# Weight transfers of four rows of two experts instead of two rows of four, and the down product moved between the halves of the up product

**Profiler page.** How to read it: one execution, slowest core, us unless ns; L and a number is a source line. 1 busy time by engine, 2 the same in 40 slices (tenths; PEclk the granted TensorE clock), 3 DMA queues, 4 the chain that set the end, 5 groups by cost and what they waited for, 6 DMA issues and landing times.

```text
span 693.8 us, 6566 instructions
## 1 busy us (share of the span) xinstructions
PE 517.7 (75%) x2683; PEld 246.9 (36%) x2683; DVE 198.5 (29%) x332; ACT 62.3 (9%) x130; POOL 12.9 (2%) x56
## 2 busy tenths in 40 slices
PE   2999999999997995774585668548755956775664
PEld 0454788548455441520161134106102501520121
DVE  1055546993855322112021111201021120102012
ACT  3040001110141000000010000000000100001002
POOL 3020000000001000000000000000000000000000
PEclk9979999996999999898899669788988976898697
DMA  9999895896396999999999999999999999999992
GB/s 305 389 312 386 314 314 202 286 341 229 145 363 242 358 409 409 365 409 410 363 413 409 410 392 411 410 407 386 410 410 379 411 409 410 397 410 409 358 400 102
DMA packets 77904, 247.93 MB, mean 357 GB/s; under 512 B 5667, under 2 KB 5691, under 8 KB 77886
## 3 DMA queue, kind: packets, MB, share of 16 engines
q1 hardware_dynamic: 77886, 247.68, 92.2%
HBM read 246.63 MB, written 1.05 MB: 357 GB/s over the span
## 4 chain that ended last, share of the span: by engine, by line
DMA 47%; PE 36%; SPq 13%; DVE 2%; issue 1%; ACT 1%; DVEq 0%; ACTq 0%
DMA late_gate<-in_expert_w_down 24%; DMA ring<-in_expert_w_gate 18%; PE ps L551 8%; PE ps L564 6%; SPq L433 5%; SPq L436 5%; PE ps L750 4%; PE ps L651 4%; PE ps L771 3%; PE ps L541 2%; DMA ring<-in_ada_w 2%; DMA arena<-in_expert_w_down 2%; PE ps L526 2%; PE ps L737 1%; SPq L445 1%
## 5 line engine op out<-in xcount | busy, mean ns | idle before, releaser
L750 PE MATMUL ps<-ring,arena 128*32 128x512 f32 x768 | 120.6, 760 | 78.4 <-DMA ring<-in_expert_w_up 62.8
L771 PE MATMUL ps<-late_gate,arena 128*32 128x512 f32 x480 | 66.1, 686 | 39.8 <-DMA late_gate<-in_expert_w_down 32.4
L750 PEld LDWEIGHTS ps<-ring,arena 128*32 128x32 f32 x768 | 24.7, 126 | 167.8 <-DMA ring<-in_expert_w_up 98.1
L737 PE MATMUL ps<-arena,xn 128*128 128x128 f32 x256 | 63.1, 423 | 8.9 <-DVE arena L1372 8.5
L737 PEld LDWEIGHTS ps<-arena,xn 128*128 128x128 f32 x256 | 61.6, 335 | 18.1 <-issue 17.6
L551 PE MATMUL ps<-ring,late_gate 128*128 128x512 f32 x128 | 58.4, 613 | 1.7 <-ACT late_gate L916 1.7
L750 PE MATMUL ps<-arena 128*32 128x512 f32 x256 | 36.5, 695 | 13.7 <-DMA arena<-in_expert_w_gate 13.7
L771 PEld LDWEIGHTS ps<-late_gate,arena 128*32 128x32 f32 x480 | 14.5, 118 | 86.8 <-DMA late_gate<-in_expert_w_down 51.7
L564 PE MATMUL ps<-late_gate,ring 128*128 128x256 f32 x192 | 41.9, 379 | 0.0
L564 PEld LDWEIGHTS ps<-late_gate,ring 128*128 128x128 f32 x192 | 36.3, 190 | 5.3 <-issue 0.5
L1361 DVE TENSOR_SCALAR arena<-arena 128x512 f32<-128x512 f32 x8 | 3.4, 427 | 121.0 <-ACT arena L997 121.0
(11 more groups left out here) (222 smaller groups left out, 334.1 us busy)
## 6 DMA issues: line engine op xcount, KB each, us to landing
ring<-in_expert_w_up SPq DMA_DIRECT2D x32, 2048.0 KB, 23.8
late_gate<-in_expert_w_down SPq DMA_DIRECT2D x30, 2048.0 KB, 12.5
ring<-in_expert_w_gate SPq DMA_DIRECT2D x16, 2048.0 KB, 14.0
arena<-in_expert_w_gate SPq DMA_DIRECT2D x16, 2048.0 KB, 17.6
ring<-in_ada_w SPq DMA_DIRECT2D x12, 2048.0 KB, 11.9
ring<-in_w_in SPq DMA_DIRECT2D x7, 2048.0 KB, 12.0
ring<-in_w_out SPq DMA_DIRECT2D x2, 2048.0 KB, 9.8
ring<-in_expert_w_down SPq DMA_DIRECT2D x4, 512.0 KB, 11.1
```

The costliest lines, as they stand in the source:

```text
L737: last = mm(ps_xy[:, j * P:(j + 1) * P], xn[:, t, j::KD], pick[:, t, :], start=(t == 0), stop=(t == TT - 1))
L750: last = mm(dst[SLOTS * k:SLOTS * (k + 1), :], xgT[:, j, SLOTS * k:SLOTS * (k + 1)], w[:, k, jj, :], start=(j == 0), stop=(j == KD - 1))
L771: last = mm(ps_xy[SLOTS * k:SLOTS * (k + 1), n * 512:(n + 1) * 512], hidT[:, j, SLOTS * k:SLOTS * (k + 1)], w(k), start=(j == 0), stop=(j ...
```

**Timings so far.**

- median of 3 runs: 699.82 us (693.58, 699.82, 700.71)
- the profiled execution's own time: 695.51 us
- its span, first to last instruction: 693.8 us
- TensorE busy: 517.7 us (75%)
- VectorE, ScalarE busy: 198.5 us (29%), 62.3 us (9%)
- mean granted TensorE clock: 0.87 of 2.4 GHz
- moved by DMA: 247.93 MB, mean 357 GB/s

**Computes.**

```python
for gi in range(N_GROUPS):                             # 4 groups of 8 experts
    a = jnp.einsum('nd,edf->nef', t, w_gate[gi])       # w_gate[gi]: (8, 1024, 512) float32
    u = jnp.einsum('nd,edf->nef', t, w_up[gi])
    hid = jax.nn.silu(a) * u * combine[:, gi, :, None]
    out = out + jnp.einsum('nef,efd->nd', hid, w_down[gi])   # w_down[gi]: (8, 512, 1024)
```

**Modification.** Three things change together.

1. **Shape of the transfers.** `UJ` goes from 2 to 4: a gate or up transfer now brings four rows (contiguous 8 KB) of two experts, and a down transfer two rows (contiguous 8 KB) of two experts. A transfer is still 2 MB. The product of a half of the rows for all four experts needs two transfers, so the units of TensorE become halves: `gate_half`, `up_half`, `down_half`, each of which waits for two transfers and releases both slots at its end (`in_used` and `down_used` go up by 2).
2. **Order on SP and TensorE.** The down half 1 of quad q-1 stands between up half 0 and up half 1 of quad q. SP issues gate 0 to 3, up 0 and 1, down 2 and 3, up 2 and 3, down 0 and 1. The waits now ask for the use of whole halves.
3. **VectorE.** `scale_y` moves into `quad`, ahead of the product with `ps_up`.

The last eight transfers keep their shape and size; their waits change.

```diff
-    UJ = 2
-    NG = KD // UJ
-    DJ = 1
+    UJ = 4
+    NG = 4
...
-            return ap.rearrange("p (k j f) -> p k j f", k=QE, j=UJ)
+            return ap.rearrange("p (k j f) -> p k j f", k=2, j=UJ)
...
-        down_w = [ap.rearrange("p (k d) -> p k d", k=QE) for ap in down_slot]
+        down_w = [ap.rearrange("p (k j d) -> p k j d", k=2, j=2) for ap in down_slot]
...
-                return rows[e][:, :, u * UW:(u + 1) * UW].rearrange("e p n -> p e n")
+                return rows[e][:, :, u // 2 * UW:(u // 2 + 1) * UW].rearrange("e p n -> p e n")
...
+            def down_part(e, j):
+                return down_rows[e][:, :, j * D:(j + 2) * D].rearrange("e p n -> p e n")
...
                 for u in range(NG):
-                    sp.wait_ge(in_used, i * (2 * NG) + (u + 1))
-                    sp.dma_start(slot4(gate_slot[u]), in_rows(gate_rows, e, u)).then_inc(gate_full[u], 16)
-                for u in range(NG):
-                    sp.wait_ge(in_used, i * (2 * NG) + (NG + u + 1))
-                    sp.dma_start(slot4(up_slot[u]), in_rows(up_rows, e, u)).then_inc(up_full[u], 16)
+                    sp.wait_ge(in_used, i * (2 * NG) + (u // 2 * 2 + 2))
+                    sp.dma_start(slot2(gate_slot[u]), in_rows(gate_rows, two(1, u), u)).then_inc(gate_full[u], 16)
+                for u in (0, 1):
+                    sp.wait_ge(in_used, i * (2 * NG) + (NG + 2))
+                    sp.dma_start(slot2(up_slot[u]), in_rows(up_rows, two(1, u), u)).then_inc(up_full[u], 16)
+                sp.wait_ge(down_used, i * KF + 2)
                 for u in range(2):
-                    sp.wait_ge(down_used, i * KF + (u + 1))
-                    sp.dma_start(slot4(down_slot[u]), down_part(before_e, 2 + u)).then_inc(down_full[u], 16)
+                    sp.dma_start(slot2(down_slot[u]), down_part(two(0, u), 2)).then_inc(down_full[u], 16)
+                for u in (2, 3):
+                    sp.wait_ge(in_used, i * (2 * NG) + (NG + 4))
+                    sp.dma_start(slot2(up_slot[u]), in_rows(up_rows, two(1, u), u)).then_inc(up_full[u], 16)
+                sp.wait_ge(down_used, i * KF + 4)
                 for u in range(2):
-                    sp.wait_ge(down_used, i * KF + (3 + u))
-                    sp.dma_start(slot4(down_slot[u]), down_part(e, u)).then_inc(down_full[u], 16)
+                    sp.dma_start(slot2(down_slot[u]), down_part(two(1, u), 0)).then_inc(down_full[u], 16)
...
             for n in range(2):
-                sp.wait_ge(in_used, last_quad * (2 * NG) + (n + 1))
+                sp.wait_ge(in_used, last_quad * (2 * NG) + 2)
...
+            def gate_half(q, h, landed):
+                pe.wait_ge(gate_full[2 * h], landed)
+                pe.wait_ge(gate_full[2 * h + 1], landed)
...
+            def down_half(h, landed):
+                pe.wait_ge(down_full[0], landed)
+                pe.wait_ge(down_full[1], landed)
+                for j in (2 * h, 2 * h + 1):
+                    for n in range(2):
+                        last = expert_out(j, n, lambda k: down_w[k // 2][:, k % 2, j % 2, n * 512:(n + 1) * 512])
+                last.then_inc(down_used, 2)
...
                 q = i + 1
-                for u in range(NG):
-                    gate_unit(q, u, i * 16 + 32)
-                for u in range(NG):
-                    up_unit(q, u, i * 16 + 32)
-                down_unit(2, i * 32 + 32)
-                down_unit(3, i * 32 + 32)
+                gate_all(q, i * 16 + 32)
+                up_half(q, 0, i * 16 + 32)
+                down_half(1, i * 32 + 32)
+                up_half(q, 1, i * 16 + 32)
                 pe.wait_ge(y_ready, q)
...
                 tt(hid, ea, ps_gate, ALU.mult).then_inc(dve_step, 1)
+                if between:
+                    between()
...
-                quad(i + 1)
-                scale_y(i + 1)
+                quad(i + 1, between=lambda: scale_y(i + 1))
```

More of the change, by code:

```diff
@@ L387, in in_rows, with slot2, first_two @@
             def in_rows(rows, e, u):
-                return rows[e][:, :, u * UW:(u + 1) * UW].rearrange("e p n -> p e n")
[L390 to L396, removed]
+                return rows[e][:, :, u // 2 * UW:(u // 2 + 1) * UW].rearrange("e p n -> p e n")
+            def down_part(e, j):
+                return down_rows[e][:, :, j * D:(j + 2) * D].rearrange("e p n -> p e n")
+            def slot2(ap):
+                return ap.rearrange("p (k n) -> p k n", k=2)
+            def first_two(u):
+                return slice(u % 2 * 2, u % 2 * 2 + 2)
             def load_first_gate(u):
-                sp.dma_start(slot4(gate_slot[u]), in_rows(gate_rows, first, u)).then_inc(gate_full[u], 16)
+                sp.dma_start(slot2(gate_slot[u]), in_rows(gate_rows, first_two(u), u)).then_inc(gate_full[u], 16)
             def load_first_up(u):
-                sp.dma_start(slot4(up_slot[u]), in_rows(up_rows, first, u)).then_inc(up_full[u], 16)
+                sp.dma_start(slot2(up_slot[u]), in_rows(up_rows, first_two(u), u)).then_inc(up_full[u], 16)
             sp.wait_ge(*unit_used(NU - RING))
@@ L418, in _ @@
             sp.wait_ge(x1_ready, 2 * TT)
-            sp.dma_start(slot4(down_slot[0]), down_part(first, 0)).then_inc(down_full[0], 16)
+            sp.dma_start(slot2(down_slot[0]), down_part(first_two(0), 0)).then_inc(down_full[0], 16)
             sp.wait_ge(acc_open, 1)
-            sp.dma_start(slot4(down_slot[1]), down_part(first, 1)).then_inc(down_full[1], 16)
+            sp.dma_start(slot2(down_slot[1]), down_part(first_two(1), 0)).then_inc(down_full[1], 16)
             sp.wait_ge(more_ready, 1)
@@ L744, in scatter, with expert_in, up_half, gate_all @@
                           y_sb[:, n * 512:(n + 1) * 512], start=False, stop=last_quad, skip_group_check=True)
-            def expert_in(dst, w, u):
+            def expert_in(dst, w, h):
                 for jj in range(UJ):
-                    j = u * UJ + jj
+                    j = h * UJ + jj
                     for k in range(QE):
                         last = mm(dst[SLOTS * k:SLOTS * (k + 1), :], xgT[:, j, SLOTS * k:SLOTS * (k + 1)],
[L751 to L756, removed]
+                                  w[2 * h + k // 2][:, k % 2, jj, :], start=(j == 0), stop=(j == KD - 1))
+                last.then_inc(in_used, 2)
+            def gate_half(q, h, landed):
+                pe.wait_ge(gate_full[2 * h], landed)
+                pe.wait_ge(gate_full[2 * h + 1], landed)
+                if h == 0:
                     pe.wait_ge(hidT_ready, q + 1)
                     pe.wait_ge(xg_lo, q + 1)
-                if u == NG // 2:
+                else:
                     pe.wait_ge(xg_hi, q + 1)
[L761 to L765, removed]
+                expert_in(ps_gate, gate_w, h)
+            def up_half(q, h, landed):
+                pe.wait_ge(up_full[2 * h], landed)
+                pe.wait_ge(up_full[2 * h + 1], landed)
+                if h == 0:
                     pe.wait_ge(placeT_ready, q + 1)
-                expert_in(ps_up, up_w[u], u)
+                expert_in(ps_up, up_w, h)
+            def gate_all(q, landed):
+                for h in range(2):
+                    gate_half(q, h, landed)
             def expert_out(j, n, w):
@@ L785, in down_first_half @@
                 pe.wait_ge(xg_hi, q + 2)
-                down_unit(0, landed)
-                down_unit(1, landed)
+                down_half(0, landed)
             def gather_next(q):
@@ L812, in _ @@
             gather_blocks(range(KD // 2, KD)).then_inc(gather_done, 1)
-            for u in range(NG):
-                gate_unit(0, u, 16)
-            for u in range(NG):
-                up_unit(0, u, 16)
+            gate_all(0, 16)
+            for h in range(2):
+                up_half(0, h, 16)
             pe.wait_ge(more_ready, 1)
@@ L837, in _ @@
             landed = more * (QUADS * 16) + QUADS * 16
[L838 to L843, removed]
+            gate_all(q, landed)
+            up_half(q, 0, landed)
+            down_half(1, more * (QUADS * 32) + (QUADS * 32 - 32))
+            up_half(q, 1, landed)
             pe.wait_ge(y_ready, q)
@@ L847, in _ @@
             pe.wait_ge(hidT_ready, q + 2)
-            for j in (0, 1):
-                down_unit(j, more * (QUADS * 32) + (QUADS * 32 - 16))
+            down_half(0, more * (QUADS * 32) + (QUADS * 32 - 16))
             for n in range(2):
@@ L1351, in _, with quad @@
             base = steps[0]
-            def quad(q, last_quad=False):
+            def quad(q, last_quad=False, between=None):
                 e = bass.ds((q % QUADS) * QE, QE)
@@ L1388, in _ @@
             q = more * QUADS + QUADS - 1
-            quad(q, last_quad=True)
-            scale_y(q)
+            quad(q, last_quad=True, between=lambda: scale_y(q))
             hidden_turned(q)
```

6 lines of the change are left out of this document (2 added, 4 removed).

**Predicted.** The prediction took the DMA weight stream, from 228 us to the landing at 680 us, as the bound. Pieces -11.9, dry spells -9.6, start +1.6 and end 0 gave -19.9 us: median 680 us, range 674 to 692.5.

**Outcome.** New time over old: 0.9705, so faster.

The changed kernel takes 676.08 us (median of 4 runs, 674.97 to 677.19) against 699.75 us (4 runs, 693.58 to 700.71). The ratio is 0.9705, with a 95% interval of 0.9663 to 0.9747. The profiled execution takes 677.04 us against 695.51, 18.5 us less. The medians lie 23.7 us apart; the executions of the kernel before are spread over 7 us, and its profiled one is among the faster.

What follows compares the result with a forecast made beforehand.

Steps and rivals of the forecast that it cites:

- Number of transfers: Weight stream: 84 transfers of 2 MB, then 4 MB left alone; transfer count unchanged, packets down by about 24,000.
- The size of the pieces: Loop's weight transfers: 8 KB pieces instead of 4 KB cut each from 5.12 to 4.98 us, -11.9 us over 84.
- The dry spells: Stream running dry around the down transfers, 1.2 us per quad plus 2.2 later: the new order removes it, -9.6 us.
- The start: First gate transfer of the loop waits for half 0 instead of unit 0, 227.88 against 226.24 us: +1.6 us.
- The end: After the last landing of weights: what follows is untouched, 0 us.
- The sum: Whole kernel: -11.9 - 9.6 + 1.6 = -19.9 us, profiled execution from 695.5 to 675.6 us.
- The 680 us for the median: Forecast median, 0.972 of before; the median before lay 4.3 us above the profiled execution. Chance of forecast 0.58.
- No gain: Rival on piece size: still a transfer every 5.12 us, -8.0 us in all, 691.8 us; chance 0.17.
- half the gain: Rival: part of 388 against 409 GB/s is the 2 KB pieces' source; some 6 us less gain, 686 us; chance 0.10.
- Dry spells stay: Rival on the slow-clock loop between down landings: 1.2 us a quad remain, -10.3 us, 689.5 us; chance 0.08.
- Large pieces travel worse: Rival: an 8 KB piece takes longer than two of 4 KB; slower above 326 ns, 719 us at 340; chance 0.07.

Runs made afterwards that it cites:

- pieces_4k: Changed kernel with its order, waits and pairs, but each 2 MB transfer again in 4 KB pieces: 687.75 us, 0.989 of before.
- best16k: best8k with each gate or up transfer of the loop one whole matrix of one expert, 16 KB pieces: 675.77 us, 0.968 of before.
- order_only: Kernel before with its transfers and units, but down units 2 and 3 between up 1 and up 2, scaling of y earlier: 686.22 us, 0.985.
- start_unit: Changed kernel with quad 0's gate in the four units of before, one signal each: 673.42 us, 0.968 of before.
- tail_split: Changed kernel with its last 2 MB cut by row instead of by expert, each row with its own signal: 673.73 us, 0.967 of before.
- unit_tail: tail_split with quad 0's gate in four units after the whole gather, as in start_unit: 673.62 us, 0.965 of before.
- old_order: Changed kernel with its 8 KB pieces and pairs, but the order of before on TensorE and SP and the old place of y's scaling: 740.02 us, 1.063.
- best8k: tail_split with quad 0's gate in four units, the first two between the halves of the first gather: 673.75 us, 0.969 of before.
- matrix_tail: unit_tail with whole matrices as gate and up transfers (16 KB pieces), up 0 and 1 ahead of down 2 and 3: 670.61 us, 0.962 of before.

**Why the prediction was right, and where it was not.**

**Number of transfers.** As forecast: 94 with 256 pieces fewer each.

**The size of the pieces: -11.9 forecast.** 5.12 to 4.98 us a transfer in the chain, over 84 transfers 11.8; with the order held fixed, pieces_4k loses 11.3 to 11.7 in all and 12.5 to 12.8 up to the last landing. The cost per piece worked out from 2 KB and 4 KB, 8.9 ns, held at 8 KB (4.98 us over 16 pieces on an engine are 311 ns, as forecast) and, by best16k, at 16 KB. The estimate by the Trainium skill (DMA: Bandwidth & Descriptors, "Why small descriptors are slow (HBM only)"), 3 cycles for each packet and -4.7 us, does not agree: the trace's term is two and a half times that.

**The dry spells: -9.6 forecast.** order_only gives -9.7 up to the last landing (-8.6 to the end, with 1.1 more behind that landing). The mechanism is shown from both sides: taken out of before by the order alone, and made six times as large by the old order with the pairs (504.1 against 444.4 us, 59.7 lost where before lost 9.6). A down half 1 took 6.48 us in the row above, near the 6.9 of the lower level that was priced, and the two transfers behind it covered it but for some 0.3 us of stream (398 GB/s in 396 to 401 us).

**The start: +1.6 forecast.** 11.77 against 10.02 us from the gather to the first transfer, +1.7. Up to the last landing the runs without it are 1.1 to 1.7 us ahead.

**The end: 0 forecast. This step missed.** "What follows that landing is untouched" holds for the code, but not for the time: from the matmuls behind the last landing to the end it is 14.6 against 13.4 us, +1.2. The additions there ran at the lower level longer, 4.79 us against 3.70. It is not the changed code that decides this: order_only, with the last matmuls of before, took 4.77, and start_unit, with those of the changed kernel, 3.70. What decides it when the code is the same stays open. tail_split and unit_tail, with shorter waits ahead of the last matmuls, took 3.70.

**The sum.** Up to the last landing -11.8 - 9.7 + 1.7 = -19.8, where -19.9 was forecast and 464.2 - 444.4 = 19.7 us less was measured. With the +1.2 of the end it is -18.6, which is what was measured from the gather. So the stream came out as worked out, and closer than single profiles of each kernel entitle one to: the changed kernel's own two differ by 0.3 us there.

The 680 us for the median were 3.9 too high for another reason. The forecast for the profiled execution was 675.6, and it took 677.0, 1.4 more. To this the forecast added 4.3 us, by which the median before lay above its profiled execution; the median after lies 1.0 below its own. One execution's front was taken over, and it wanders by more than that.

**The rivals.** No gain, and half the gain, from the pieces: refuted by pieces_4k. Dry spells stay: refuted for this order; old_order shows what stood behind it. Large pieces travel worse: refuted at 8 KB by the changed kernel and at 16 KB by best16k. The 16 KB instruction packets, which were its evidence, took the same 0.1% of the engines' span in both, while weight pieces of 16 KB ran at 426 GB/s in best16k; so it isn't their size that slows the packets.

**What to carry to other kernels.**

When a stream of transfers is the bound, count pieces: two stretches of the same kernel with different piece lengths give the cost of a piece, and the gain from longer ones can be computed before building it. Then, for each slot, compare the time from a landing to the next landing in that slot with what is queued behind it; where a slot is freed by the product on the last transfer in the queue, the queue runs dry, and moving that product ahead of others is worth more the larger the unit is. Compare variants from an event behind which the code differs, when what comes ahead of it wanders by more than the effect.

**What the runs showed that was not expected.**

- The part before the experts, the same work in all, ended anywhere from 213.9 to 219.5 us in twelve profiles. Its cause wasn't traced.
- The granted clock decides small edits. Behind the wait of 1.69 us that cut the first gather, the next unit stayed at 0.50 throughout (best8k). With the wait of 3.41 us ahead of the last matmuls broken into shorter ones, they and the additions had 1.00 instead of 0.50 (tail_split), worth 3 us together with the shorter work. And with the same code at the end, behind a wait of 3.41 or 3.34 us, the additions took 4.79 us in the changed kernel and 3.70 in start_unit, so 1.1 us between two single profiles can be this alone.
- Pieces of 16 KB gave slices of up to 434 GB/s in this page of matrix_tail:

```profile
GB/s 303 388 298 386 335 343 159 305 319 254 143 306 403 182 431 424 414 432 425 430 405 425 424 407 434 426 423 398 432 421 424 430 426 425 419 433 422 419 404 148
```
